# Two pieces of VectorE work placed elsewhere: a softplus polynomial in the projections, a low-part subtraction on GpSimd

**Profiler page.** One profiled execution on the slowest core, in us unless ns is written; L12 is line 12 of the kernel. 1 busy time (PEld: TensorE's weight loads), 2 busy tenths in 40 slices (PEclk: granted clock), 3 DMA queues, 4 the chain that ended last, 5 costly groups with the idle time before them and its releaser, 6 DMA issues.

```text
span 3523.1 us, 38935 instructions
## 1 busy us (share of the span) xinstructions
PE 3405.2 (97%) x16270; PEld 2658.0 (75%) x16278; DVE 1626.6 (46%) x2118; ACT 1232.6 (35%) x1772; POOL 433.5 (12%) x338
## 2 busy tenths in 40 slices
PE   8988999999999999999999999999999999999998
PEld 6754477688888888887578788878888875878886
DVE  5455566443335535564234534475455533352233
ACT  3265465432223332224533322233222236332222
POOL 0100012212220100112011100110101210210001
PEclk9999999999999999999999999999999999999999
DMA  5311653334442334223032344433421321222221
GB/s 188 130 61 42 185 192 132 102 131 143 140 138 99 119 135 133 84 98 124 19 108 94 133 139 142 133 117 103 153 102 67 120 96 48 96 82 96 94 90 58
DMA packets 78351, 393.41 MB, mean 112 GB/s; under 512 B 8416, under 2 KB 17120, under 8 KB 45024
## 3 DMA queue, kind: packets, MB, share of 16 engines
q1 hardware_dynamic: 66048, 370.41, 31.1%
q10 hardware_dynamic: 12128, 20.52, 1.6%
HBM read 372.02 MB, written 18.87 MB: 111 GB/s over the span
## 4 chain that ended last, share of the span: by engine, by line
PE 91%; DVE 4%; ACT 3%; issue 1%; DMA 0%; POOL 0%; SPq 0%; DVEq 0%; ACTq 0%; POOLq 0%
PE pb L676 22%; PE pb L678 21%; PE pb L677 21%; PE pb L583 3%; PE pb L644 2%; PE pb L645 2%; PE pb L652 2%; PE pb L581 2%; PE pb L835 1%; PE pb L853 1%; PE pb L708 1%; PE pb L816 1%; DVE wl L1939 1%; PE pb L1183 1%; ACT wh L1276 1%
## 5 line engine op out<-in xcount | busy, mean ns | idle before, releaser
L1939 DVE TENSOR_TENSOR wl<-w,wh 128x2048 fp32r<-128x2048 f32 (+2 forms) x266 | 587.3, 2208 | 921.4 <-ACT wh L1276 919.1
L676 PE MATMUL pb<-XH,wh 128*128 128x512 f32 (+1 forms) x2488 | 984.1, 396 | 10.3 <-DVE wl L1939 9.6
L678 PE MATMUL pb<-XH,wl 128*128 128x512 f32 (+1 forms) x2488 | 969.9, 390 | 0.0
L677 PE MATMUL pb<-XL,wh 128*128 128x512 f32 (+1 forms) x2488 | 969.8, 390 | 0.0
L1276 ACT ACTIVATE wh<-w 128x2048 fp32r<-128x2048 f32 (+2 forms) x266 | 475.1, 1787 | 283.5 <-PE pb L678 195.0
L676 PEld LDWEIGHTS pb<-XH,wh 128*128 128x128 f32 (+1 forms) x2488 | 465.9, 187 | 117.6 <-DVE wl L1939 11.5
L677 PEld LDWEIGHTS pb<-XL,wh 128*128 128x128 f32 (+1 forms) x2488 | 466.0, 187 | 101.5 <-issue 4.5
L678 PEld LDWEIGHTS pb<-XH,wl 128*128 128x128 f32 (+1 forms) x2488 | 465.6, 187 | 100.5
L2843 POOL TENSOR_TENSOR HL<-tmps,HH 128x512 fp32r<-128x512 f32 x120 | 165.8, 1384 | 1328.4 <-ACT HH L1583 1328.4
L676 PE MATMUL pb<-HH,wh 128*128 128x512 f32 x768 | 306.6, 399 | 0.0
L678 PE MATMUL pb<-HH,wl 128*128 128x512 f32 x768 | 303.7, 395 | 0.0
(11 more groups left out here) (468 smaller groups left out, 4065.5 us busy)
## 6 DMA issues: line engine op xcount, KB each, us to landing
w<-in_f_in SPq DMA_DIRECT2D x88, 1024.0 KB, 5.0
mreg<-in_mod_w SPq DMA_DIRECT2D x144, 512.0 KB, 3.7
w<-in_f_out SPq DMA_DIRECT2D x32, 1024.0 KB, 4.9
w<-in_w_up SPq DMA_DIRECT2D x16, 1024.0 KB, 5.0
w<-in_w_dn SPq DMA_DIRECT2D x16, 1024.0 KB, 5.0
w<-in_m_g SPq DMA_DIRECT2D x16, 1024.0 KB, 5.0
w<-in_f_out SPq DMA_DIRECT2D x16, 768.0 KB, 4.2
w<-in_w_rm SPq DMA_DIRECT2D x8, 1024.0 KB, 6.1
```

The source lines that it names most:

```text
L676: mm(dst, hi[:, cs], xh[:, k, :], start=k == 0, stop=False)
L677: mm(dst, hi[:, cs], xl[:, k, :], start=False, stop=False)
L678: x = mm(dst, lo[:, cs], xh[:, k, :], start=False, stop=fin)
L1939: tt(low[:, 0:s.cols], wslots[b % 3][:, 0:s.cols], h[:, 0:s.cols].bitcast(F32), ALU.subtract).then_inc(*DV.up(("lo", b), ("w_free", b)))
```

**Starting point.**

| what | before |
|---|---|
| median of 3 runs (lowest to highest) | 3526.53 us (3525.08 to 3529.15) |
| the profiled execution's own time | 3525.08 us |
| its span in the profile | 3523.1 us |
| PE busy | 3405.2 us, 97% of the span |
| VectorE (DVE) busy | 1626.6 us, 46% |
| ScalarE (ACT) busy | 1232.6 us, 35% |
| GpSimd (POOL) busy | 433.5 us, 12% |
| chain that ended last | PE 91%, DVE 4%, ACT 3%, issue 1% |
| low part of a weight group on VectorE, 128x2048, x266 | mean 2208 ns |
| low part `XL` of `merged` on VectorE, 128x512, x16 | 676/679/1784 ns (min/median/max) |
| low part `HL` on GpSimd, 128x512, x120 | mean 1384 ns, min/median/max 1282/1296/2211 |

**Reference program.**

```python
def rg_lru(xr, w_a, b_a, w_i, b_i, lam):          # first block
    ...
    log_a = -RGLRU_C * r.astype(jnp.float32) * jax.nn.softplus(-lam.astype(jnp.float32))
    a = jnp.exp(log_a)
    ...

def token_mixer(h, ...):                          # each layer of the second block
    ...
    y_b = attn @ attn_w_out
    merged = jax.nn.sigmoid(g_a) * y_a + jax.nn.sigmoid(g_b) * y_b
    return merged @ w_out
```

**Change tried.** Two ScalarE instructions (`|lam|` and its exponential) go from after the projections to between stages `k` and `c`. The VectorE instructions that make `softplus` out of it (`log1p_tail` and four more, 23 instructions on 128x8) go from between the two passes of the sparse attention to between stages `k` and `c`. In each of the two layers of the second block, the eight low parts `XL` of `merged` are written by GpSimd, after its eight additions that make `merged`, and no longer by VectorE. What is computed stays the same.

```diff
@@ -1377,6 +1377,9 @@
                     actf(kvd[j // 2][0:64, 2 * (j % 2) + g, :], bank[64 * g:64 * g + 64, :], ACT.Copy).then_inc(
                         *AC.up(("plain", j, g)))
 
+            actf(u1, p("lam", 0, 8), ACT.Abs).then_inc(*AC.up())
+            act.wait_ge(*AC.now())
+            actf(u1, u1, ACT.Exp, scale=-1.0).then_inc(*AC.up(("lam_exp",)))
             run(st_of["c"], c_out)
             run(st_of["q"], rope_in(4, SC))
             barrier(AC, act, "proj")
@@ -1385,9 +1388,6 @@
             actf(lgate, banks[7][:, 0:192], ACT.Abs).then_inc(*AC.up())
             act.wait_ge(*AC.now())
             actf(lgate, lgate, ACT.Exp, scale=-1.0).then_inc(*AC.up())
-            actf(u1, p("lam", 0, 8), ACT.Abs).then_inc(*AC.up())
-            act.wait_ge(*AC.now())
-            actf(u1, u1, ACT.Exp, scale=-1.0).then_inc(*AC.up(("lam_exp",)))
             act.wait_ge(*AC.now())
             actf(lgate, lgate, ACT.Ln, bias=c("one")).then_inc(*AC.up(("log_gate",)))
             for kv in range(2):
@@ -2021,6 +2021,15 @@
 
             run(st_of["k"], lambda j, o, bank: k_out(j - 1) if j else None)
             k_out(3)
+            dve.wait_ge(*at("lam_exp"))
+            log1p_tail(sp4, u1, u2, u3)
+            ts(u1, p("lam", 0, 8), -1.0, 0.0, ALU.mult, ALU.max).then_inc(*DV.up())
+            own()
+            tt(sp4, sp4, u1, ALU.add).then_inc(*DV.up())
+            own()
+            ts(sp4, sp4, 4.0, None, ALU.mult).then_inc(*DV.up())
+            own()
+            ts(nsp8, sp4, -2.0, None, ALU.mult).then_inc(*DV.up(("sp4",)))
 
             def c_out(j, o, bank):
                 for g in range(2):
@@ -2153,15 +2162,6 @@
                 pass
             nsa_pads()
             nsa_shift()
-            dve.wait_ge(*at("lam_exp"))
-            log1p_tail(sp4, u1, u2, u3)
-            ts(u1, p("lam", 0, 8), -1.0, 0.0, ALU.mult, ALU.max).then_inc(*DV.up())
-            own()
-            tt(sp4, sp4, u1, ALU.add).then_inc(*DV.up())
-            own()
-            ts(sp4, sp4, 4.0, None, ALU.mult).then_inc(*DV.up())
-            own()
-            ts(nsp8, sp4, -2.0, None, ALU.mult).then_inc(*DV.up(("sp4",)))
             for what, n in NSA_KEYS:
                 if what == "c":
                     cmp_soft(n)
@@ -2765,9 +2765,6 @@
                         tt(ya[:, j, :], ya[:, j, :], tmps[at_ % 4][:, :], ALU.mult).then_inc(*DV.up(("gated2", l, at_)))
 
                 run(st_of[("mg", l)], mg_out)
-                for k in range(8):
-                    dve.wait_ge(*at("xh", ("mg", l), k))
-                    tt(XL[:, k, :], mg[:, k, :], XH[:, k, :].bitcast(F32), ALU.subtract).then_inc(*DV.up(("xl", ("mg", l), k)))
                 gains(r, 1.0)
 
                 def mo_out(j, o, bank):
@@ -2788,6 +2785,13 @@
 
             def own():
                 pool.wait_ge(*PO.now())
+
+            def low(r, k, x, *free):
+
+                for f in free:
+                    pool.wait_ge(*f)
+                pool.wait_ge(*at("xh", r, k))
+                tt(XL[:, k, :], x, XH[:, k, :].bitcast(F32), ALU.subtract).then_inc(*PO.up(("xl", r, k)))
 
             def rope_c(r, n, t, C):
                 pool.wait_ge(*at("rope_in", r))
@@ -2904,6 +2908,8 @@
                     own()
                     pool.wait_ge(*at("gated2", l, 2 * j))
                     tt(mg[:, j, :], ya[:, j, :], yb[:, j, :], ALU.add).then_inc(*PO.up(("mg", l, j)))
+                for k in range(8):
+                    low(("mg", l), k, mg[:, k, :])
                 y_adds(r)
                 ffn(l, 1)
             PO.note(("bar", "end", "pool"))
```

**Predicted.** PE was taken to bound the kernel. Waits of 4.6 us at stage c and 8.2 us at the low parts, 12.8 together, plus 1.7 us of lower clock gave 3541 us, with 3536 to 3547 holding it 8 times in 10.

**Outcome.** Slower: a run takes 0.66% more time than it did.

| what | before | after |
|---|---|---|
| median (lowest to highest) | 3526.28 us (3525.08 to 3529.15) | 3550.46 us (3544.07 to 3555.09) |
| ratio | 1 | 1.0066, 95% interval 1.0050 to 1.0082 |
| span of the profiled execution | 3523.1 us | 3549.6 us |
| PE busy | 3405.2 us | 3422.4 us |
| VectorE busy | 1626.6 us | 1613.4 us |

The kernel became slower, as forecast, but by 24.2 us where 14.5 were forecast, and outside the range.

A forecast was written before the change was run, and what follows sets the result against it.

The forecast's parts named there:

- The tail at its new place: Stage c: VectorE is already late there, so the tail ahead of its copy makes PE start that tile about 4.6 us later.
- The tail's old place: Between the two attention passes: nothing comes back, since VectorE idles 4.57 us there until PE releases it.
- The rival by which PE would run 4.6 us earlier: Attention pass starts 4.6 us earlier, cancelling stage c; with half the low-part wait absorbed, about 3530.5 us; chance of same 0.06.
- GpSimd's pace: Low parts of merged: eight subtractions at 1.30 to 1.38 us make PE wait; 4.1 us in each layer, 8.2 in both.
- The clock: Matmuls behind the longer waits at three places run at a lower granted clock: 0 to 4 us, 1.7 likeliest.

**Why the direction was right and the time wrong.**

The main cause of the loss is that PE waits, at three places, for work that the change puts on an engine that is already late there (VectorE, once) or too slow for it (GpSimd, twice). In the traced pair these waits grew by 4.6 us at stage `c` and by 5.1 us at the low parts in each of two layers, 14.8 us together. With each half of the change alone the kernel took 3540.4 and 3541.0 us against 3527.9, 12.5 and 13.1 us more, 25.6 together, about the 24.2 us of the whole change. With the same tail one stage later, or with three of the eight low parts on GpSimd, it took 3527.9 us both times: no added wait, no loss.

**The tail at its new place: right.** The prediction charged stage `c` with the tail's whole 4.6 us, since VectorE's copy there already released PE late. The wait grew from 0.75 to 5.31 us, 4.56 more.

**The tail's old place: right.** The prediction gave nothing for it. VectorE's idle time behind it went from 4.57 to 9.41 us. With the tail moved and the old place filled again by 24 instructions of the same shape the kernel took 3538.1 us, against 3540.4 without the filler. The rival by which PE would run 4.6 us earlier there did not happen.

**GpSimd's pace: right in kind, too low in size.** The prediction let GpSimd make eight low parts at 1.30 to 1.38 us each and PE wait 3.8 to 4.5 us in each layer, 8.2 us in both. The delay was 5.1 us in each layer, 10.2 in both. Seven of the eight ran faster than assumed (median 1.28 us), but one took 3.32 us: VectorE wrote the low part of the next weight group (128x2048, 2.63 us) at the same time. The fourth subtraction took 3.3 us in both layers, with the whole change and with the low parts alone moved; no run took the collision away. Before the change VectorE did its own eight first and that group after them; taken off them, it started the group during GpSimd's. What was freed on VectorE was given back as a collision. Without its 2.0 us the delay would have been about 3.1 us in each layer, an estimate, less than forecast. The Trainium skill, page "SBUF — State Buffer", section "SBUF: two separate sides", says that GpSimd and a VectorE instruction with two SBUF inputs take the port pair they share as an exclusive lock, and that the loser waits for the whole instruction. The trace agrees: 3.32 us is close to 1.28 + 2.29, the two instructions' times alone (2.29 is the same VectorE instruction elsewhere in this trace), less an overlap of 0.25.

**The clock: the step that failed.** The prediction put 1.7 us, at most 4, on matmuls at a lower clock behind the waits. Of the 9.7 us between the forecast loss of 14.5 and the measured 24.2, the longer waits explain 2.0; the clock term was too small by nearly all of the rest. In the traced pair the three places lost 19.4 us, of which 14.8 are waits. The other 4.6 us are half clock: the stretch behind the wait of the first layer was granted 0.50 for 9 us. They are net of a wait of 0.9 us for ScalarE in each layer that no longer shows, and of the half clock that the kernel before had there too (0.84 over 11 us). The last 7.1 us of the pair lie outside those places. Over all executions, 18 before and 13 after, the mean granted clock was 0.9856 before and 0.9815 after. One minus the granted share, times the span, gives 51 and 66 us, 15 more, where the two mean times differ by 22 us. The Trainium skill, page "TensorE: Matmul & The Clock Gate", section "Terms", prices throttled time in the same way, by the time times one minus the granted share. The executions of the kernel before show less than that price; a likely reason is that half clock costs nothing while PE waits. Those at a clock of 0.983 had spans 8.8 us longer than those at 0.987 (3531.5 against 3522.7 us), where the product gives 14. At that rate the 15 us are worth about 9 us, an estimate, and 14.8 us of waits and 9 of clock make the 24 us measured. The split is rough: the same sum for the low parts alone, 10.2 us of waits and about 7 of clock, gives 17 us where 13.1 were measured over four executions.

**What stays open.** Part of the clock loss is the executions' own. With the tail one stage later the traced execution had the same half-clock stretches in the attention and in the state-space tables as the change, 3.4 and 4.3 us, at a median of no change. But the kernels that waited had a lower mean clock than their waits explain: 0.9832 and 0.9836 with the tail at stage `c`, without and with filler at its old place, against 0.9856 before. That is 7 to 8.5 us by the same product, of which the half clock seen right behind the wait is at most half. Yet when the wait was doubled to 10.1 us by a filler beside the tail, the time did not rise further (3538.1 us, 12.2 above before). Why a wait 90 us into the kernel should go with a lower clock later, and whether it does or the few executions only fell so, is not settled. The prediction's range of 3536 to 3547 us took the clock as a small correction at three places. The measured loss behaves like a quantity of the whole kernel with a spread of its own: the kernel before already varies by 12 us from execution to execution.

**What to carry to other kernels.**

Before work is moved to an idle engine or an idle-looking place, compare its pace with the consumer's there: 1.28 us per tile against a demand every 0.23 us costs the difference times the tiles, less the head start, while three tiles of eight were free (3527.9 us). Ask also what the relieved engine will start earlier, and whether that collides with the work just moved. Where PE sets the time, price an added wait above its length, with a wide range: here two halves with 4.6 and 10.2 us of added waits cost 12.5 and 13.1 us.

**What the runs showed of the hardware.**

One GpSimd subtraction of 128x512 in float32 took 1.28 us alone, 1.74 us beside VectorE's instructions of the same shape (5.16 us for three), and 3.32 us beside one VectorE instruction of 128x2048. VectorE paid too: its five of 128x512 took 6.88 us beside GpSimd's three, and the one of 128x2048 took 2.63 us instead of 2.29. The granted clock fell to half behind waits of PE that came in five pieces of 0.7 to 1.0 us within 6.7 us, and not only behind the single wait of 5.3 us. The same instructions with the same waits ran at either clock in different executions: the first pass of the attention took 3.4 us more in three of the traced kernels, 2.7 in one, and 0.1 us or less in three others.
